# Dealing the modulation-row products of the third mixer out in pairs, and moving the first merge slabs and the second layer's first loads within the DMA queue

## The chip, the cores and the metric

The kernel runs on one core of one Trainium2 chip. The metric is the device time of one launch in microseconds (us), the median of several runs. Engines: PE (TensorE, matrix multiply), DVE (VectorE), ACT (ScalarE), POOL (GpSimd), SP (SyncE, which here only issues DMA transfers).

## The reference: what is computed

Two layers of a trunk are run over 640 tokens of width 1024 (128 of a context group, 512 of a sample group) with shared weights. A layer, cut to what matters:

```python
mod = silu(cond) @ ada_w + ada_b                    # one row of 6 x 1024 per group
sh1, sc1, g1, sh2, sc2, g2 = split(mod, 6)
h = x * (1 + sc1) + sh1
proj = h @ w_in                                     # 1024 x 9744
o = [gated_delta(...), retention(...), gla(...)]    # three mixers, each a scan in two directions
gates = sigmoid(merge).reshape(b, t, 3, 1024)       # merge: the last 3 x 1024 columns of proj
mixed = sum(gates * einsum('btnm,nmd->btnd', o, w_branch), axis=2)
x = layernorm(ALPHA * x + g1 * (mixed @ w_out))
h = x * (1 + sc2) + sh2
x = layernorm(ALPHA * x + g2 * peer(h))             # 8 heads x 16 gathered expert rows a token
```

All of it is in float32. The third mixer (`gla`) is a gated linear attention whose decay differs by column.

## The kernel before, in words

Tokens lie in five blocks of 128 (four of the sample group, one of the context). A layer goes through stages in order: `mods1` (modulate x, transpose into `hT`), then for each of the three mixers a projection stage, five turns (one block for each direction in each turn, the context block last) and an output stage; then `merge` (24 steps for each of two groups of blocks, A and B), `resid`, `peq` and the expert stages. Every engine runs its own program in order; stages hand over by semaphores that count marks.

**Weights in slabs.** Weight matrices pass through SBUF in slabs of 128 x 8 x 512 floats (2 MB; a branch slab half of that). Each slab has a fixed buffer (`s0`, `s1`, the ring halves `a0`, `a1` and others) and a place in the list `slabs_of_layer`. `load_slab` (L456 to 460) lets SP wait until the slab that held the buffer before is used up, then issues one transfer. SP works through its list in order, so a transfer that waits for a buffer holds up everything behind it.

**The modulation row in chunks.** The row `mod` of a layer is made in chunks of 512 columns. The first layer's first four chunks are made at the start. The other chunks of the first layer, and the second layer's first ones, are made in the turns of the first layer's third mixer (`IN_TURN`: 3, 3, 2, 2, 2 in its five turns), the rest in those of the second layer (2, 2, 2, 2, 0). For a chunk, PE multiplies `condT` (two columns of 128 stationary) with a slab of `ada_w`: eight accumulating products of 128 x 512 (`row_chunk`, L779 to 785; line 783). DVE adds the bias (`row_sum`, L1626), and SP stores the row to the scratch tensor `mod_scratch` (L472). All these chunk slabs share the one buffer `s0`: the load of the next is issued when the last of the eight products of the one before is done (semaphore `row_product`).

**A turn of the third mixer** on PE (`hg_turn`, L1058): KQ for each direction (L1065); the first chunk; then seven levels, each with four 128 x 128 matmuls for each direction (L1076). A second chunk follows level 1, a third follows level 3. After level 2 come four transposes a direction (L1084), after level 5 the state update of both directions (L965), and at the end the output (L958, L959). DVE's side (L1905 on): differences for level 0 to 2 (L1911, L1913, L1923), then in each level the products with q (L1942) that PE's level needs, and the masked copy of PE's scores (L1930); `row_sum` at the end of levels 1, 3 and 5. ACT takes exponentials between them (L1466), POOL multiplies with k (L2242). The first chunk uses PSUM bank `ps[3]`, the second `ps[7]`, the third `ps[3]` again; the update uses both, so PE waits until the chunks of the turn have been summed.

A product or a matmul of a level in float32 appears in the profile as two records; a chunk is a group "x16", a level of both directions "x16", KQ of both directions "x16".

**From the third mixer to the merge.** At the end of the turns SP loads the gate slab of the mixer's output (`hgg`), stores the last row and loads the first merge slab, which waits for the output stage's first gate. It then waits for that stage to be over (`hgo.join`) and issues x for the residual (L554), two norm rows (L477), six transfers of final states to the outputs (L558), the sub-keys (L560), and then the branch slab, the second merge slab and the second branch slab. A merge step on PE is eight matmuls with the merge slab (L1115) and four with the branch slab (L1123).

**The start of a layer.** SP loads the first two weight slabs, conv weights and other small parameters (L509 to 514), x (L519), six states (L522) and, as soon as they exist, the four modulation rows, each broadcast to 128 partitions (`load_mod`, L482). DVE's `modulate` (L1630, L1632) waits for x and for all four rows; PE's transposes (L794), the small matmuls with `wba` (L834) and the first projection (L775) follow.

Of the kernel before, what the change touches and what calls it, by code (L numbers as in the profile page):

```python
# [150 lines left out]
def trunk_program(nc, A, plan, debug=None):  # L151
    ctx = ExitStack()
    with ctx:
# [291 lines left out]
        def _(sp):  # L445
# [10 lines left out]
            def load_slab(l, name):  # L456
                _, kind, col, kc, buf, layer = slab_of[l, name]
                for before in slab_before[l, name]:
                    slab_free(sp, before)
                sp.dma_start(slab_at(l, name)[:, 0:kc, :], slab_src(kind, layer)[:, :, col:col + 512]).then_inc(slab_loaded[buf], 16)  # L460
# [44 lines left out]
            for l in range(DEPTH):  # L505
                names = slab_names[l]
                setup.join(sp)
                load_slab(l, names[0])
                sp.dma_start(rows[0:60, :], A["dn_conv_w"][bass.ds(l, 1)].rearrange("a k (b p) -> (a k b) p", p=P)).then_inc(params_loaded, 16)  # L509
# [4 lines left out]
                sp.dma_start(wba[:, :, :], slab_src("in", l)[:, :, C_BA:C_BA + 16], allow_slow_non_contiguous=True).then_inc(params_loaded, 16)  # L514
                load_slab(l, names[1])
                if l == 0:
                    sp.dma_start(EARLY_ROWS, A["ada_b"][bass.ds(0, 1), 0:EARLY * 512].partition_broadcast(GROUPS)
                                 .rearrange("p a n -> p (a n)")).then_inc(early_bias_loaded, 16)
                sp.dma_start(X, x_dram.rearrange("b p d -> p b d")).then_inc(x_loaded, 16)  # L519
                for m, name in enumerate(("state_delta", "state_ret", "state_hgrn")):  # L520
                    for d in DIRS:
                        sp.dma_start(heads(states[:, m, d, :]),  # L522
                                     A[name].rearrange("a l d h k v -> (a l) d k h v")[bass.ds(l, 1), d].rearrange("a k h v -> k (a h) v")
                                     ).then_inc(states_loaded, 16)
                first = names.index(("dn", 0))
                if l == 0:
# [4 lines left out]
                    sp.wait_ge(rows_stored, 16)  # L531
                for q in (0, 1):
                    for g in range(GROUPS):
                        load_mod(l, MOD[:, q, g, :], q, g, mods_1_loaded)
                late = chunk_no(l, 0, 0)
# [15 lines left out]
                store_row(l, len(CHUNKS[l]) - 1)  # L551
                load_slab(l, ("merge", "A", 0, 0))
                hgo.join(sp)
# [6 lines left out]
                sp.dma_start(rows[0:P, :], A["peer_subkeys"][bass.ds(l, 1)].rearrange("a s n k -> n (a s) k")).then_inc(params_loaded, 16)  # L560
                first_a = names.index(("merge", "A", 0, 0))
                for name in names[first_a + 1:first_a + 4]:
                    load_slab(l, name)
                sp.wait_ge(rows_stored, stored + 16)
# [193 lines left out]
        def _(pe):  # L758
# [20 lines left out]
            def row_chunk(l, i, out):  # L779

                need_slab(pe, l, ("row", i))
                for k in range(KC):
                    last = mm(out[0:GROUPS, :], condT[:, GROUPS * k:GROUPS * k + GROUPS], slab_at(l, ("row", i))[:, k, :],  # L783
                              start=(k == 0), stop=(k == KC - 1))
                last.then_inc(row_product, 1)

# [30 lines left out]
            for l in range(DEPTH):  # L817
# [5 lines left out]
                if l == 0:  # L823
                    for i in range(EARLY):
                        row_chunk(l, i, ps[4 + i])
                for b in range(NB):
# [222 lines left out]

                def late_chunk(n, i):  # L1050

                    if i < IN_TURN[l][n]:
                        no = chunk_no(l, n, i)
                        if i == 2:
                            pe.wait_ge(row_summed, no - 1)
                        row_chunk(l, no, ps[(3, 7, 3)[i]])

                def hg_turn(n):  # L1058
                    hg.pe.begin()
                    for d in DIRS:  # L1060
                        U = HGU[d]
                        B = U["ps"]
                        w(hg.act, ("kst", d))
                        for h in range(H):
                            last = mm(B[0][:, h * P:(h + 1) * P], U["kst"][:, h, :], HG["q"][:, h, block_cols(n, d)], start=True, stop=True)  # L1065
                        hg.pe.mark(last, ("KQ", d))
                    late_chunk(n, 0)
                    for lv in range(LEVELS):
                        for d in DIRS:
                            U = HGU[d]  # L1070
                            B = U["ps"]
                            w(hg.dve, ("XQ", lv, d))
                            w(hg.pool, ("XK", lv, d))
                            w(hg.dve, ("AT", lv - 2, d) if lv >= 2 else ("AT0", d))
                            for h in range(H):
                                last = mm(B[lv % 2][:, h * P:(h + 1) * P], U["XX"][:, lv % 4, h, :], U["XX"][:, lv % 4, h, :], start=True, stop=True)  # L1076
                            hg.pe.mark(last, ("A", lv, d))
                        if lv in (1, 3):
                            late_chunk(n, 1 if lv == 1 else 2)
                        if lv == 2:  # L1080
                            for d in DIRS:
                                w(hg.dve, ("khT", d))
                                for h in range(H):
                                    last = nc.tensor.transpose(HGU[d]["ps"][2][:, h * P:(h + 1) * P], HGU[d]["khT"][:, h, :], C["ident"])  # L1084
                                hg.pe.mark(last, ("ktok", d))
                        if lv == 5:
                            pe.wait_ge(row_summed, chunk_no(l, n, IN_TURN[l][n]))
                            for d in DIRS:
                                w(hg.act, ("khat", d))
                                update(hg, HGU[d], d, heads(block_of(VTOK, n, d)))  # L1090
                    for d in DIRS:
                        w(hg.dve, ("AT", LEVELS - 1, d))
                        w(hg.dve, ("qg", d))
                        output(hg, HGU[d], 2, d, heads(block_of(VTOK, n, d)))
                    turn_over(hg, pe, "pe")
# [489 lines left out]
        def _(dve):  # L1585
# [131 lines left out]
            for l in range(DEPTH):  # L1717
# [187 lines left out]
                def hg_turn(n):  # L1905
# [29 lines left out]
                    for lv in range(LEVELS):  # L1935
# [9 lines left out]
                        if lv == 1:  # L1945
                            for d in DIRS:
# [6 lines left out]
                                hg.dve.mark(tt(U["qg"], U["eG"], HG["q"][:, :, block_cols(n, d)], ALU.mult), ("qg", d))  # L1953
                        if lv % 2 == 1 and lv // 2 < IN_TURN[l][n]:
                            row_sum(l, chunk_no(l, n, lv // 2), ps[(3, 7, 3)[lv // 2]])
                    scores(LEVELS - 1)
# [372 lines left out]
```

## Time and profile before

| what | value |
|---|---|
| median of 3 runs | 6655.9 us (6647.66 to 6689.75) |
| profiled execution | 6667.5 us |
| span of that execution, first to last instruction | 6665.2 us |
| mean granted TensorE clock | 0.86 of full speed |
| PE, DVE, POOL, ACT busy | 69%, 64%, 46%, 18% of the span |
| third mixer's turns, first layer | 955 to 1221 us |
| third mixer's turns, second layer | 4276 to 4516 us |
| start of the second layer | 3358 to 3404 us |

Busy time is a share of the whole span, over stages with different limits; what an edit is worth is read in its own stage. In a row of the timeline stand the start, the time, the engine, the line, the operation with its tiles, the count, and in brackets how long the engine was idle before and what released it. "SPq" rows are transfers that SP issues; their time is that of issuing, not of the transfer.

### The profile page before, as it was taken

The numbers are of one execution on the slowest core, as the hardware profiler recorded it, in microseconds if no ns is written. First come the engines' busy times: TensorE is split into PE (matmuls) and PEld (weight loads), VectorE is DVE, ScalarE is ACT, GpSimd is POOL, SyncE is SP. The second block draws the span as 40 slices with busy tenths as digits, with TensorE's granted clock in tenths as the row PEclk, the third lists the DMA queues.
The fourth block names the chain that finished last, engine by engine and source line by source line (L and its number), as shares of the span: only waits on it lengthen the run. The fifth ranks groups of instructions, "written<-read, shape, count | busy, mean of one in ns | idle before, by whom it ended". The sixth has DMA issues, their size and how long they took to land. (4 is left out here: it accounts for less than half of the span.)

```text
span 6665.2 us, 53607 instructions
## 1 busy us (share of the span) xinstructions
PE 4610.6 (69%) x17649; PEld 2708.0 (41%) x17649; DVE 4242.6 (64%) x8313; ACT 1195.3 (18%) x2398; POOL 3086.2 (46%) x2828
## 2 busy tenths in 40 slices
PE   6989898898664708080868898978987655362617
PEld 3786545665222303030337855557642222120202
DVE  2551436339788797989435514471597788979883
ACT  1521132110111101010124211431101111010101
POOL 0000002117777777777700000130277777777775
PEclk8999999999887959595979999989998888686859
DMA  4001012349999999999930010124599999999998
GB/s 158 26 0 38 26 65 101 143 169 350 384 346 360 370 409 383 396 389 393 413 109 26 0 38 26 64 76 155 221 336 395 328 395 377 402 373 406 380 413 331
DMA packets 507350, 1627.70 MB, mean 244 GB/s; under 512 B 48337, under 2 KB 60775, under 8 KB 506935
## 3 DMA queue, kind: packets, MB, share of 16 engines
q0 software_dynamic: 368640, 1342.34, 52.1%
q1 hardware_dynamic: 138474, 282.46, 11.8%
q8 instruction: 119, 1.95, 0.1%
q14 instruction: 117, 0.95, 0.0%
HBM read 1605.65 MB, written 21.59 MB: 244 GB/s over the span
## 5 line engine op out<-in xcount | busy, mean ns | idle before, releaser
L1195 PE MATMUL ps<-slab,arena 128*128 128x512 f32 x744 | 355.5, 617 | 670.6 <-DMA slab<-in_peer_v,peer_idxs 665.4
L1195 PE MATMUL ps<-arena 128*128 128x512 f32 x1128 | 532.1, 607 | 72.9 <-DMA arena<-in_peer_v,peer_idxs 53.2
L775 PE MATMUL ps<-hT,slab 128*128 128x512 f32 (+1 forms) x2048 | 569.0, 440 | 6.1 <-DVE arena L1701 6.1
L1195 PE MATMUL ps<-states,arena 128*128 128x512 f32 x792 | 375.4, 614 | 264.4 <-DMA states<-in_peer_v,peer_idxs 192.3
L2287 POOL DMA_INDIRECT arena<-in_peer_u,peer_idxs x400 | 475.1, 1188 | 169.0 <-issue 99.6
L1540 ACT ACTIVATE arena<-consts,arena 128x128 f32<-128x128 f32 x800 | 313.6, 400 | 1255.1 <-PE ps L1195 1250.8
L2134 DVE CUSTOM_DVE_ANT_0 arena<-arena 128x1024 f32<-128x1024 f32 x400 | 494.3, 1243 | 25.0 <-DMA arena<-in_peer_u,peer_idxs 21.9
L1195 PEld LDWEIGHTS ps<-slab,arena 128*128 128x128 f32 x744 | 135.7, 194 | 886.5 <-issue 823.5
L2242 POOL TENSOR_TENSOR slab<-slab,arena 128x256 f32<-128x256 f32 x140 | 161.7, 1181 | 706.5 <-ACT slab L1466 706.5
L2287 POOL DMA_INDIRECT states<-in_peer_u,peer_idxs x300 | 353.9, 1180 | 267.6 <-PE ps L1151 151.5
L1195 PE MATMUL ps<-hT,arena 128*128 128x512 f32 x456 | 217.8, 616 | 375.5 <-DMA hT<-in_peer_v,peer_idxs 373.8
L2287 POOL DMA_INDIRECT arena<-in_peer_v,peer_idxs x400 | 413.6, 1034 | 133.8 <-issue 92.1
L2216 POOL TENSOR_TENSOR arena<-arena,consts 128x512 f32<-128x512 f32 x20 | 29.2, 1459 | 913.9 <-DVE arena L1782 860.8
L1115 PE MATMUL ps<-hT,slab 128*128 128x256 f32 (+1 forms) x1536 | 433.1, 435 | 3.0 <-DVE arena L1701 3.0
L775 PEld LDWEIGHTS ps<-hT,slab 128*128 128x128 f32 x2048 | 315.1, 193 | 258.6 <-issue 258.6
L2134 DVE CUSTOM_DVE_ANT_0 states<-states,arena 128x1024 f32<-128x1024 f32 x300 | 369.2, 1234 | 57.6 <-DMA states<-in_peer_u,peer_idxs 51.4
L2134 DVE CUSTOM_DVE_ANT_0 slab<-slab,arena 128x1024 f32<-128x1024 f32 x296 | 361.9, 1224 | 35.9 <-DMA slab<-in_peer_u,peer_idxs 24.8
L2287 POOL DMA_INDIRECT states<-in_peer_v,peer_idxs x300 | 318.7, 1062 | 99.5 <-issue 72.9
L1195 PEld LDWEIGHTS ps<-arena 128*128 128x128 f32 x1128 | 199.2, 190 | 403.3 <-issue 315.4
L2287 POOL DMA_INDIRECT slab<-in_peer_u,peer_idxs x296 | 308.0, 1041 | 90.3 <-issue 90.0
L1115 PEld LDWEIGHTS ps<-hT,slab 128*128 128x128 f32 x1536 | 295.3, 192 | 126.2 <-issue 5.0
L1195 PEld LDWEIGHTS ps<-states,arena 128*128 128x128 f32 x792 | 145.5, 194 | 491.9 <-issue 400.1
(316 smaller groups left out, 9299.0 us busy)
## 6 DMA issues: line engine op xcount, KB each, us to landing
slab<-in_w_in SPq DMA_DIRECT2D x50, 2048.0 KB, 7.9
slab<-in_ada_w SPq DMA_DIRECT2D x24, 2048.0 KB, 8.1
arena<-in_w_branch SPq DMA_DIRECT2D x24, 1024.0 KB, 12.0
arena<-mod_scratch SPq DMA_DIRECT2D x36, 512.0 KB, 11.3
slab<-in_w_out SPq DMA_DIRECT2D x8, 2048.0 KB, 12.2
slab<-in_peer_wq SPq DMA_DIRECT2D x6, 2048.0 KB, 17.8
x_scratch<-arena SPq DMA_DIRECT2D x16, 512.0 KB, 5.6
arena<-in_peer_u,peer_idxs POOLq DMA_INDIRECT x400, 7.1
```

The lines of the kernel that those rows point to most:

```text
L775: last = mm(bank(i0 + c, part), wt[:, k, c * P:(c + 1) * P], hT[:, k, t0:t0 + tn], start=(k == 0), stop=(k == KC - 1))
L1115: last = mm(ps[i % 2][:, 0:tn], slab_at(l, ("merge", g, m, hf))[:, k, c * P:(c + 1) * P], hT[:, k, t0:t0 + tn], start=(k == 0), stop=(k == ...
L1195: last = mm(ps[4 + half][:, :], diag[i % DIAGS], row(e, 1, j)[:, 512 * half:512 * half + 512], start=(i == 0), stop=(j == PE_SLOTS[-1]))
L1540: fn(diag[i % DIAGS], C["ident"], ACT.Copy, scale=PK["coef"][:, j:j + 1]).then_inc(diag_ready, 1)
L2134: v.tensor_tensor_reduce(out=row(e, 0, j), in0=row(e, 0, j), in1=h_block(e), scale=1.0, scalar=0.0, op0=ALU.mult, op1=ALU.add, accum_out=P ...
L2216: dn.pool.mark(g_.tensor_tensor(U["GRm"], U["GRm"], bc_mid(C[f"neg{d}"], H), ALU.add), ("GRm", d))
L2242: hg.pool.mark(g_.tensor_tensor(x, x, halves4(HG["k"][:, H * d:H * d + H, block_cols(n, d)], lv, d), ALU.mult), ("XK", lv, d))
L2287: g_.indirect_dma_start(out=row(e, table, j), out_offset=None, in_=rows_of, in_offset=bass.IndirectOffsetOnAxis(ap=PKU["idxs"][:, e * SLOT ...
```

## The change

- **Chunks in pairs.** `row_chunk` becomes a generator that yields after each of its first seven products. A new function `late_products` is called at numbered points of a turn: point 0 and 1 after KQ of direction 0 and 1, point 2 + 2 x level + direction after each half level. The first chunk starts at point 0, the second at 5 (after level 1, direction 1), the third at 10 (after level 4, direction 0); each advances by two products at four points in a row.
- **Row sums.** DVE sums the chunks at the end of levels 1, 4 and 6 (before: 1, 3 and 5).
- **Update.** PE does the state update after level 6 (before: after level 5).
- **First merge slabs.** The branch slab, the second merge slab and the second branch slab of group A are issued right behind the first merge slab, ahead of `hgo.join` and what follows it.
- **Second layer's first loads.** The small parameters come first, then x, the four modulation rows, the first two slabs and then the states. In the first layer the order stays.

```diff
             for l in range(DEPTH):
                 names = slab_names[l]
                 setup.join(sp)
-                load_slab(l, names[0])
+                first = names.index(("dn", 0))
+
+                def load_mods_1():
+                    for q in (0, 1):
+                        for g in range(GROUPS):
+                            load_mod(l, MOD[:, q, g, :], q, g, mods_1_loaded)
+                if l == 0:
+                    load_slab(l, names[0])
...
-                load_slab(l, names[1])
                 if l == 0:
+                    load_slab(l, names[1])
...
                 sp.dma_start(X, x_dram.rearrange("b p d -> p b d")).then_inc(x_loaded, 16)
+                if l > 0:
+                    load_mods_1()
+                    load_slab(l, names[0])
+                    load_slab(l, names[1])
                 for m, name in enumerate(("state_delta", "state_ret", "state_hgrn")):
...
-                for q in (0, 1):
-                    for g in range(GROUPS):
-                        load_mod(l, MOD[:, q, g, :], q, g, mods_1_loaded)
+                    load_mods_1()
...
                 load_slab(l, "hgg")
                 store_row(l, len(CHUNKS[l]) - 1)
-                load_slab(l, ("merge", "A", 0, 0))
+                first_a = names.index(("merge", "A", 0, 0))
+                for name in names[first_a:first_a + 4]:
+                    load_slab(l, name)
                 hgo.join(sp)
...
-                first_a = names.index(("merge", "A", 0, 0))
-                for name in names[first_a + 1:first_a + 4]:
-                    load_slab(l, name)
                 sp.wait_ge(rows_stored, stored + 16)
...
                 for k in range(KC):
                     last = mm(out[0:GROUPS, :], condT[:, GROUPS * k:GROUPS * k + GROUPS], slab_at(l, ("row", i))[:, k, :],
                               start=(k == 0), stop=(k == KC - 1))
+                    if k < KC - 1:
+                        yield
                 last.then_inc(row_product, 1)
...
-                def late_chunk(n, i):
-
-                    if i < IN_TURN[l][n]:
-                        no = chunk_no(l, n, i)
-                        if i == 2:
-                            pe.wait_ge(row_summed, no - 1)
-                        row_chunk(l, no, ps[(3, 7, 3)[i]])
+                CHUNK_POINTS = (0, 5, 10)
+
+                def late_products(n, running, point):
+
+                    for i in range(IN_TURN[l][n]):
+                        start = CHUNK_POINTS[i]
+                        if point == start:
+                            no = chunk_no(l, n, i)
+                            if i == 2:
+                                pe.wait_ge(row_summed, no - 1)
+                            running.append(row_chunk(l, no, ps[(3, 7, 3)[i]]))
+                        if start <= point < start + 4:
+                            next(running[i], None)
+                            next(running[i], None)
...
                         hg.pe.mark(last, ("KQ", d))
-                    late_chunk(n, 0)
+                        late_products(n, running, d)
                     for lv in range(LEVELS):
...
                             hg.pe.mark(last, ("A", lv, d))
-                        if lv in (1, 3):
-                            late_chunk(n, 1 if lv == 1 else 2)
+                            late_products(n, running, 2 + 2 * lv + d)
...
-                        if lv == 5:
+                        if lv == 6:
                             pe.wait_ge(row_summed, chunk_no(l, n, IN_TURN[l][n]))
...
-                        if lv % 2 == 1 and lv // 2 < IN_TURN[l][n]:
-                            row_sum(l, chunk_no(l, n, lv // 2), ps[(3, 7, 3)[lv // 2]])
+                        for i, after in enumerate((1, 4, 6)):
+                            if lv == after and i < IN_TURN[l][n]:
+                                row_sum(l, chunk_no(l, n, i), ps[(3, 7, 3)[i]])
```

## Rows read from the trace of the kernel before

**Rows 1.** The first line of the page of the whole execution.

```profile
span 6665.2 us, 53607 instructions
```

**Rows 2.** Windows, a line a turn: us, then busy us of each engine, clock, DMA.

```profile
4425.00:4473.30 48.30, 39.90 (x217) 25.42 (x217) 36.95 (x61) 14.30 (x37) 16.34 (x14) 0.89 0.25 88
4473.30:4516.50 43.20, 27.18 (x184) 25.88 (x184) 36.54 (x58) 12.96 (x34) 13.64 (x14) 0.83 0.00 1
sum 506.50, PE 399.56 PEld 256.58 DVE 369.74 ACT 145.03 POOL 161.66; mean PE 39.96 PEld 25.66 DVE 36.97 ACT 14.50 POOL 16.17
```

**Rows 3.** Timeline of the second layer's fourth turn, of PE, SP and DVE.

```profile
4425.00 3.79 PE L1065 MATMUL ps<-arena 128*128 128x128 f32 x16 [5.33 <-ACT arena L1455]
...
4428.72 7.65 PE L783 MATMUL ps<-slab,small 128*2 128x512 f32 x16
...
4436.39 0.39 SPq L460 DMA_DIRECT2D slab<-in_ada_w  x1
...
4439.07 2.05 PE L1076 MATMUL ps<-slab 128*128 128x128 f32 x16 [0.73 <-DVE slab L1942]
...
4444.11 8.47 PE L783 MATMUL ps<-slab,small 128*2 128x512 f32 x16 [2.99 <-DMA slab<-in_ada_w]
...
4453.78 0.73 DVE L1930 COPY_PREDICATED arena<-level_mask,ps 128x512 f32<-128x512 uint8 x1 [5.08 <-PE ps L1076]
...
4457.56 3.96 PE L1076 MATMUL ps<-slab 128*128 128x128 f32 x32 [0.33 <-DVE slab L1942]
...
4465.10 0.49 PE L958 MATMUL ps<-arena 128*128 128x128 f32 x2
```

**Rows 4.** Timeline of the turn without chunks, PE and DVE.

```profile
4473.29 3.78 PE L1065 MATMUL ps<-arena 128*128 128x128 f32 x16 [4.35 <-ACT arena L1455]
...
4477.10 0.69 DVE L1913 TENSOR_TENSOR arena<-ps,consts 128x512 f32<-128x512 f32 x1 [0.42 <-PE ps L1065]
...
4484.39 5.56 PE L1076 MATMUL ps<-slab 128*128 128x128 f32 x32 [7.32 <-DVE slab L1942]
```

**Rows 5.** Timeline of the first layer's first turn, second and third chunk.

```profile
973.85 7.03 PE L783 MATMUL ps<-slab,small 128*2 128x512 f32 x16 [2.70 <-DMA slab<-in_ada_w]
...
980.91 0.39 SPq L460 DMA_DIRECT2D slab<-in_ada_w  x1
...
988.77 8.72 PE L783 MATMUL ps<-slab,small 128*2 128x512 f32 x16 [3.25 <-DMA slab<-in_ada_w]
```

**Rows 6.** Windows, the stretch of KQ in the turn of rows 3.

```profile
4425.00:4428.70 3.70, 3.70 (x16) 3.49 (x16) 1.29 (x2) 1.76 (x4) 0.00 (x0) 0.50 0.00 0
```

**Rows 7.** Timeline of the merge's first steps, second layer (4556 on) and first layer.

```profile
4556.50 5.27 PE L1115 MATMUL ps<-hT,slab 128*128 128x256 f32 x16 [1.52 <-DVE arena L1701]
...
4566.54 0.49 SPq L460 DMA_DIRECT2D arena<-in_w_branch  x1
...
4572.48 3.78 PE L1123 MATMUL ps<-arena 128*128 128x256 f32 x8 [10.71 <-DMA arena<-in_w_branch]
...
4579.86 1.89 PE L1123 MATMUL ps<-arena 128*128 128x256 f32 x8
...
1278.95 3.78 PE L1123 MATMUL ps<-arena 128*128 128x256 f32 x8 [10.95 <-DMA arena<-in_w_branch]
```

**Rows 8.** Timeline of the second layer's start, SP's issues and DVE's first work.

```profile
3369.19 0.39 SPq L460 DMA_DIRECT2D slab<-in_w_in  x1
...
3375.09 3.96 SPq L519 DMA_DIRECT2D arena<-x_scratch  x1
...
3393.19 2.35 SPq L482 DMA_DIRECT2D arena<-mod_scratch  x4
...
3403.75 1.22 DVE L1630 TENSOR_TENSOR arena<-arena 128x1024 f32<-128x1024 f32 x1 [22.55 <-DMA arena<-mod_scratch]
```

**Rows 9.** Windows within the second layer's first transfers.

```profile
3384.00:3388.00 4.00, 0.00 (x0) 0.00 (x0) 0.00 (x0) 0.00 (x0) 0.00 (x0) 0.50 1.02 413
...
3396.00:3400.00 4.00, 0.00 (x0) 0.00 (x0) 0.00 (x0) 0.00 (x0) 0.00 (x0) 0.50 0.99 247
```

More of the change, by code:

```diff
@@ L524, in _ @@
                                      ).then_inc(states_loaded, 16)
-                first = names.index(("dn", 0))
                 if l == 0:
@@ L824, in _ @@
                     for i in range(EARLY):
-                        row_chunk(l, i, ps[4 + i])
+                        for _ in row_chunk(l, i, ps[4 + i]):
+                            pass
                 for b in range(NB):
@@ L1048, in _ @@
                 hgp.join(pe)
-                def late_chunk(n, i):
-                    if i < IN_TURN[l][n]:
-                        no = chunk_no(l, n, i)
-                        if i == 2:
-                            pe.wait_ge(row_summed, no - 1)
-                        row_chunk(l, no, ps[(3, 7, 3)[i]])
+                CHUNK_POINTS = (0, 5, 10)
[10 more added lines that the diff above has]
+                            next(running[i], None)
                 def hg_turn(n):
+                    running = []
                     hg.pe.begin()
```

## The prediction, made blind

> **What bounds the kernel now.** The profiled execution spans 6665.2 us [rows 1] and took 6667.5 us in all, 11.6 us above the median of the three runs (6655.9 us); the sum below is made on this execution and its result added to the median. I read first the windows of the ten turns of the third mixer, then the timeline of one turn, then the two other places that the diff touches.
>
> The windows give each turn a line [rows 2]. The reader is to see that no engine fills a turn: PE 39.9, DVE 37.0 of 48.3 us in the turn at 4425.0, and that the one turn without chunks of the modulation row (4473.3, 43.2 us) is only 5 us shorter than this one, which has two chunks. So of these chunks, 7 to 8 us of PE work each, about two thirds are hidden already. The nine turns with chunks take 506.5 - 43.2 = 463.3 us.
>
> The timeline of the turn at 4425.0 shows how [rows 3]. PE does the KQ matmuls (3.79), then the first chunk (7.65), and only then could level 0 run, at 4436.29. In the turn without chunks PE does nothing in that place, and level 0 starts 11.1 us after KQ all the same (4473.29 to 4484.39, idle 7.32, released by DVE) [rows 4]: DVE's differences set that time, and the first chunk is free. At 4436.39, as the first chunk ends, SP issues the load of the next slab into the one buffer s0. Level 1 ends at 4441.1, PE waits 2.99 us, and the second chunk starts at 4444.11, 7.72 us after the load was issued. From there PE works through (8.47, levels 2 to 6, update, output from 4465.10). So the chain of a turn is: DVE to level 0, end of the first chunk, a load of 7.7 us, the second chunk, and 21.0 us from its start to the output. What counts is **when the first chunk ends**, since that frees s0.
>
> **The change part by part.**
>
> *Products in twos, first chunk.* Two of its eight products now stand between KQ of direction 0 and KQ of direction 1. At full clock a whole chunk takes 7.03 [rows 5], a pair of products 1.76. DVE works in order and needs KQ of direction 1 before its differences (in the turn without chunks it waits 0.42 us for it already [rows 4]). A cold start (granted clock 0.50 in the stretch of KQ, the lower level of 1.2 GHz [rows 6]) costs 3.79 for KQ instead of 2.05 for as many matmuls of a level [rows 3], 1.74, and 0 to 0.6 in the chunk behind (7.03 to 7.65) [rows 3, 5]; I take the middle, 2.05 for one. Its last 0.3 now falls on the pair. So KQ ends 1.76 + 0.3 = 2.1 later, at 5.9 after its start, and level 0 starts at 13.2 instead of 11.1. The second pair lies beside DVE's differences and costs nothing. The last two pairs now stand behind level 0's two halves: 2.05 + 3.52 = 5.6. PE has by then idled for 13.2 - 5.9 - 1.8 = 5.5 us, which before the first chunk filled, so one more cold start of 2.05 falls here. The chunk ends at 13.2 + 5.6 + 2.05 = 20.8 after KQ's start, against 11.4 at 4436.39: **9.4 later**. Floor: no cold start at all, 1.76 + 5.6 behind 11.1 = 18.5, 7.0 later. Ceiling: all of it at half clock, 3.5 behind 11.1 and 11.2 = 25.8, 14.4 later.
>
> *The load and the second chunk.* The load of s0 can't be issued before that end, so its 7.7 us follow, and PE, which still takes its instructions in order, stands at the first pair of the second chunk from the end of level 1 on: some 6 us of idle where 2.99 stood. Behind it are levels 2 to 6. From there on the same matmuls follow as before, in another order. The eight products run among levels 2 and 3; DVE's share is hidden (it waited 0.33 before level 4 [rows 3]). The cold start here was 0 to 1.4 (7.03 to 8.47) and is 2.05 now: with the mean and the 0.33, +0.3 to +1; I take 0.3. So **+9.7 a turn**, nine turns: 87 us.
>
> *Third chunk.* Two turns have one. Its load starts when the second ends (980.91 to 988.77, 7.86 us [rows 5]), and levels 2 and 3 with the transposes, 5.0 us between the end of the second chunk, 4452.58, and 4457.56 [rows 3], lay beside it. Now all but the last half level stand ahead of the second's end, and half a level 4 comes into the wait: 5 - 2 = +3 a turn, +6.
>
> *Update behind level 6.* It stood between levels 5 and 6, and PE worked from 4457.56 to the output at 4465.10 [rows 3]; the order changes, the sum doesn't: 0. It has as many matmuls as a level; if its place behind level 6 left PE idle elsewhere, it would cost a level's 2.05 us a turn, 20 in ten. *Row sums at later levels:* DVE does them as before, each behind a chunk that has ended; only the sum of a third chunk can wait for the last pair, 1.76, in two turns; 0 to 4, taken as 0.
>
> *First merge slabs.* At 4556.50 the first gate matmuls run; then PE sits idle for 10.71 us (10.95 in the first layer) until the branch slab lands, which SP issued at 4566.54 behind the residual, norm, six state and key transfers [rows 7]. After the change SP issues that load, the second gate slab and second branch slab ahead of those, as soon as the buffers are free, while PE is still on the mixer's gate product. The wait goes. With it goes the cold branch matmul, 3.78 against 1.89. 10.71 + 1.89 = 12.6 and 10.95 + 1.89 = 12.8: **-26** with 0.3 for the next gate step. What is late next is nothing for eight steps of PE: the transfers that are moved back by three issues are needed by the residual behind 24 steps. Bounds -21 (the idle alone) and -27.
>
> *Second layer's first loads.* DVE's first work of the layer waits until 3403.75 for the modulation rows, idle 22.55 us [rows 8]. SP issued these four at 3393.19, behind two slabs of 2 MB (the first at 3369.19), X (3375.09) and six states. The transfers run one behind another at 413 GB/s for the slabs and X and at 247 for the small rows [rows 9]. Taken from ahead of them: 4.2 MB at 413, 10.2 us, and six states of 0.26 MB at 247, 6.4 us: 16.6. But the parameters' own small transfers, which ran under the first slab, now stand open: SP needs 3375.09 - 3369.19 = 5.9 us to get to X, less the two slab issues some 3; I take **-13**. Bounds -6 (X and the rows slowed as before) and -17. Late next are the slabs: 4.2 MB behind the rows, landed some 10 us later, when PE is still at the transposes and the small matmuls ahead of them; the states are needed a whole projection later.
>
> *Sum:* +87 + 6 - 26 - 13 = **+54 us**; 6667.5 becomes 6721 in the profile, the median 6710.
>
> **The rivals.**
>
> *A, faster: the chunks vanish.* The pairs fill PE's idle places and each turn comes down to the turn without chunks, 43.2: 463.3 - 9 x 43.2 = -74.5, with -39 for the loads, 6542. For it: PE is busy 39.9 of 48.3 us [rows 2]. Against it: 2.99 us idle before the second chunk is a wait for s0, and dealing holds s0 longer. It decides from the point where the second slab has landed by the end of level 1; its load would have to be issued 7.7 us before that, and the first chunk ends only one level before it.
>
> *B, neutral turns.* DVE's time, not PE's, would set the turn, so that the later load hides: only the queue moves count, -39: 6617. For it: DVE is busy 37.0 of 48.3 us [rows 2]. Against it: DVE stands idle 5.08 us at the second chunk's end already, waiting for PE [rows 3].
>
> *C, slower: the clock stays low.* After the two pauses the engine starts cold each time; if all of the dealt stretch stays at half rate, the ceiling of 14.4 a turn holds: 9 x 14.4 + 6 - 39 = +97, 6753. For it: granted clock 0.83 over the turn with most idle [rows 2]. Against: the chunk behind KQ mostly runs at full rate. The Trainium skill (TensorE: Matmul & The Clock Gate, "HAM oscillation — how this bites in real kernels") advises doing all K-tiles of a tile before a wait for a DMA, so that the clock doesn't fall, which speaks against dealing a chunk out; the turns here agree as far as the start after a pause is the slow one (3.79 against 2.05).
>
> *D, the queue moves give nothing.* If both waits are ended by another transfer than the one moved up, +93 stays: 6749. For it: the first wait of the layer has several semaphores. Against: PE's 10.71 us is put down to the branch slab, and its issue stands 5.9 us before its end.
>
> **How the numbers follow.** Forecast 0.66, A 0.04, B 0.08, C 0.14, D 0.08. The forecast's own range: 7.5 to 11.5 a turn with the loads at -44 to -30, that is +30 to +80, 6686 to 6736. For 8 in 10 the range must take in C and D and leave out A and B: 6650 to 6755, which reaches down for turns below the floor and for runs of the kernel that differ by some 40 us. A measurement here can tell about 1% from no change, 66.6 us. Slower by over 1%: C, most of D, and the top of the forecast (over 11 us a turn), 0.14 + 0.07 + 0.09 = 0.30. Faster by over 1%: A and a little, 0.05. The rest 0.65.
>
> **What would show it.** Right: SP's loads for the second chunk about 9 us later after KQ; PE's wait before it 6 us instead of 3; turns with two chunks some 10 us longer than before, with three some 13; KQ of direction 1 some 2 us later; no idle before the first branch matmul; DVE's first modulation about 21 us after SP's first issue of the second layer instead of 34.6. Wrong: turns of under 50 us, or PE's wait for s0 gone; then the second chunk does not hang on the first one's end as I read it.

## The result, and the profile after

The changed kernel takes 6748.7 us (median of 4 runs, 6745.73 to 6761.38) against 6671.5 us (4 runs, 6647.66 to 6689.75): ratio 1.0121, 95% interval 1.008 to 1.0163, 77 us slower. The forecast was +54 us. The profiled execution took 6748.9 us, against 6667.5 [rows 1].

```profile
span 6746.7 us, 53607 instructions
```

The windows of the ten turns, from one KQ start to the next (the turn that answers to the one of [rows 2], then the turn without chunks, then the sum over all ten):

```profile
4492.44:4553.00 60.56, 44.59 (x216) 26.05 (x216) 36.47 (x61) 14.25 (x37) 15.02 (x14) 0.84 0.20 70
4553.00:4593.70 40.70, 27.47 (x184) 26.37 (x185) 35.23 (x58) 12.74 (x34) 13.74 (x14) 0.75 0.00 1
...
sum 616.62, PE 443.99 PEld 262.79 DVE 364.21 ACT 144.18 POOL 149.01; mean PE 44.40 PEld 26.28 DVE 36.42 ACT 14.42 POOL 14.90
```

The turns took 616.6 us where they took 506.5 [rows 2]: +110, against a forecast of +93. PE is busy 444.0 us in them instead of 399.6, with the same matmuls: 44 us of the loss is work that takes longer, for the most part because more of it runs at the lower clock, and the rest is idle time.

The timeline of that turn, PE and SP, answers to [rows 3]:

```profile
4492.44 2.08 PE L1083 MATMUL ps<-arena 128*128 128x128 f32 x8 [5.33 <-ACT arena L1472]
4494.45 3.30 PE L790 MATMUL ps<-slab,small 128*2 128x512 f32 x4
4497.68 1.16 PE L1083 MATMUL ps<-arena 128*128 128x128 f32 x8
4498.77 1.88 PE L790 MATMUL ps<-slab,small 128*2 128x512 f32 x4
4506.16 2.07 PE L1094 MATMUL ps<-slab 128*128 128x128 f32 x8 [5.51 <-DVE slab L1959]
4508.16 3.27 PE L790 MATMUL ps<-slab,small 128*2 128x512 f32 x4
4511.36 1.16 PE L1094 MATMUL ps<-slab 128*128 128x128 f32 x8
4512.45 1.88 PE L790 MATMUL ps<-slab,small 128*2 128x512 f32 x4
...
4514.36 0.39 SPq L460 DMA_DIRECT2D slab<-in_ada_w  x1
...
4522.42 3.57 PE L790 MATMUL ps<-slab,small 128*2 128x512 f32 x4 [6.11 <-DMA slab<-in_ada_w]
4525.92 2.08 PE L1094 MATMUL ps<-slab 128*128 128x128 f32 x8
4527.93 1.93 PE L790 MATMUL ps<-slab,small 128*2 128x512 f32 x4
4529.79 1.16 PE L1094 MATMUL ps<-slab 128*128 128x128 f32 x8
...
4553.00 3.78 PE L1083 MATMUL ps<-arena 128*128 128x128 f32 x16 [4.35 <-ACT arena L1472]
```

The chain is the one forecast. The first pair parts the two KQ; level 0 starts 13.7 us after KQ; the last two pairs follow its halves; only then, 21.9 us after KQ (before: 11.4), can SP issue the load of s0; PE waits 6.11 us (before: 2.99) and starts the second chunk 8.1 us after that issue. Three times in the turn PE comes out of a pause of 5 to 6 us, and each time the first half level or KQ takes 2.07 or 2.08 instead of 1.16 and the first pair 3.27 to 3.57 instead of 1.88. The window of the third shows the clock (0.50 in the column behind POOL, the lower of the two levels):

```profile
4522.40:4528.00 5.60, 5.58 (x13) 2.19 (x14) 0.00 (x0) 0.00 (x0) 0.00 (x0) 0.50 0.00 0
```

The merge's start, SP and PE, second layer, answers to [rows 7]:

```profile
4632.01 0.58 SPq L460 DMA_DIRECT2D arena<-in_w_branch  x1
...
4636.70 5.38 PE L1132 MATMUL ps<-hT,slab 128*128 128x256 f32 x16 [1.55 <-DVE arena L1718]
4641.91 1.89 PE L1140 MATMUL ps<-arena 128*128 128x256 f32 x8
...
4647.09 1.89 PE L1140 MATMUL ps<-arena 128*128 128x256 f32 x8
...
4764.53 25.99 PE L1155 MATMUL ps<-slab,arena 128*128 128x512 f32 x60 [1.59 <-POOL arena L2276]
```

The branch slab is issued 4.7 us ahead of the first gate matmul instead of 10 us behind it; the second step's branch matmul runs 10.4 us after the first gate (before: 4579.86 - 4556.50 = 23.4), and no idle stands before the first. The gain is kept: from that gate to the multiplication with `w_out` (last row) it is 127.8 us, in the kernel before 140.8 (from 4556.50 [rows 7] to this row):

```profile
4697.30 27.71 PE L1138 MATMUL ps<-slab,arena 128*128 128x512 f32 x64 [1.59 <-POOL arena L2258]
```

The second layer's start, SP and DVE, answers to [rows 8]:

```profile
3421.57 0.36 SPq L516 DMA_DIRECT2D rows<-in_dn_conv_w  x1
...
3424.73 2.73 SPq L482 DMA_DIRECT2D arena<-mod_scratch  x4
...
3427.50 8.15 SPq L460 DMA_DIRECT2D slab<-in_w_in  x2
...
3439.18 1.23 DVE L1647 TENSOR_TENSOR arena<-arena 128x1024 f32<-128x1024 f32 x1 [11.10 <-DMA arena<-mod_scratch]
```

DVE begins 17.6 us after SP's first issue, before 34.6. So the places of the diff account for +110 - 26 - 17 = +67 of the 81 us between the two profiled executions. The traces show where the other 14 lie: from the second layer's first `w_out` matmul to the end of the span it is 1982.2 us in the changed kernel and 1967.9 in the kernel before. The diff changes nothing there, and over the fourteen profiled executions of this document that stretch takes 1967.9 to 2002.1 us, so this difference is within what one such stretch varies by.

### The profile page after: what moved, and what is told of

Read it like the earlier page. It is cut to its first block and busy times, and to the rows that moved or that the text cites. A ratio compares the mean times of both kernels' runs of the same rounds, so it can differ in the third digit from the quotient of the medians.

```text
span 6746.7 us, 53607 instructions
## 1 busy us (share of the span) xinstructions
PE 4649.4 (69%) x17649; PEld 2706.1 (40%) x17649; DVE 4237.3 (63%) x8313; ACT 1194.6 (18%) x2398; POOL 3085.3 (46%) x2828
## 5 line engine op out<-in xcount | busy, mean ns | idle before, releaser
L2152 DVE CUSTOM_DVE_ANT_0 arena<-arena 128x1024 f32<-128x1024 f32 x400 | 494.8, 1243 | 34.6 <-DMA arena<-in_peer_u,peer_idxs 30.6
## 6 DMA issues: line engine op xcount, KB each, us to landing
slab<-in_w_out SPq DMA_DIRECT2D x8, 2048.0 KB, 10.6
```

The lines of the kernel that those rows point to most:

```text
L2152: v.tensor_tensor_reduce(out=row(e, 0, j), in0=row(e, 0, j), in1=h_block(e), scale=1.0, scalar=0.0, op0=ALU.mult, op1=ALU.add, accum_out=P ...
```

## The experiments

**First set: do the parts add, and which piece of the dealing costs?** The theory: everything lost hangs on the time at which the first chunk ends, since that holds s0. The rival: the dealing costs by itself (pieces, pauses), wherever the chunk ends.

*e1_queue_only*, the two moves in the queue without the dealing:

```diff
+                if l > 0:
+                    load_mods_1()
+                    load_slab(l, names[0])
+                    load_slab(l, names[1])
...
+                for name in names[first_a:first_a + 4]:
+                    load_slab(l, name)
                 hgo.join(sp)
```

> The kernel before with the two moves in SP's queue alone (first merge slabs, second layer's first loads); the turns as before. If the two moves are worth what the profile of the changed kernel shows (idle before the first branch matmul gone in both layers, 12.8 each; DVE's first modulation 17.0 us nearer to SP's first issue of the layer): -43 us, ratio to before about 0.9935, turns of two chunks at 46 to 51 us. If something else is late there (rival D of the prediction): within 10 us of before, ratio 0.998 to 1.001.

Measured: 6637.2 against 6674.0 us, ratio 0.9942 [0.9924, 0.996]. The queue moves gain 37 us alone, so D is out; this run's theory gave -43.

*e2_deal_only*, the dealing, row sums and update without the moves:

```diff
+                        late_products(n, running, d)
...
+                            late_products(n, running, 2 + 2 * lv + d)
...
-                        if lv == 5:
+                        if lv == 6:
```

> The kernel before with the dealt products, the later row sums and the later update, SP's queue as before. If the gain and the cost of the change simply add: the turns cost what they cost in the changed kernel, +113 in the nine turns with chunks and -2 in the one without, so +110 us, ratio to before about 1.0165. If the turns owe part of it to the moved loads, less: 1.012 or below.

Measured: 6792.8, ratio 1.0184 [1.0151, 1.0217], +119 us by the medians. +119 and -37 make +82, the whole change +77: the two parts add, as far as the spread lets one tell.

*e3_first_whole*, the changed kernel with its first chunk in one piece behind KQ of direction 1; the others still in pairs:

```diff
-                CHUNK_POINTS = (0, 5, 10)
+                CHUNK_POINTS = (1, 5, 10)
...
-                        if start <= point < start + 4:
-                            next(running[i], None)
-                            next(running[i], None)
+                        if start <= point < start + (1 if i == 0 else 4):
+                            for _ in range(8 if i == 0 else 2):
+                                next(running[i], None)
```

> The changed kernel, but the first chunk of a turn runs whole behind KQ of both directions, as before the change; second and third chunk stay dealt out in pairs. Theory (a late end of the first chunk holds s0): the first chunk ends 11 to 12 us after KQ's start instead of 21.5, PE's wait before the second falls from 6 to about 3 us, turns of two chunks come to 49 to 51 us, the time to about 0.994 to 0.997 of before. Rival (pairs between the levels cost by themselves, wherever s0 is free): only the delay of KQ goes, 2 us a turn, the turns stay at 57 to 59 and the time at 1.008 of before.

Measured: 6643.0, ratio 0.9955 [0.9941, 0.9969]. This edit of the schedule is worth 106 us. The second layer's third turn on PE:

```profile
4335.70 3.78 PE L1083 MATMUL ps<-arena 128*128 128x128 f32 x16 [5.34 <-ACT arena L1472]
4339.41 7.47 PE L790 MATMUL ps<-slab,small 128*2 128x512 f32 x16
4346.82 2.05 PE L1094 MATMUL ps<-slab 128*128 128x128 f32 x16
4349.76 2.05 PE L1094 MATMUL ps<-slab 128*128 128x128 f32 x16 [0.89 <-DVE slab L1959]
4355.02 3.57 PE L790 MATMUL ps<-slab,small 128*2 128x512 f32 x4 [3.21 <-DMA slab<-in_ada_w]
```

The chunk ends 11.2 us after KQ, level 0 follows at once, and the wait is back at 3.21. The theory held, though this run alone can't tell the hold of s0 from the place of the pieces, since both go with it. The turns sum to 508.8 us, where those of e1 sum to 497.7 and those of the kernel before, with the same schedule as e1, to 506.5 [rows 2]: whether the other two chunks are dealt out for nothing stays open here.

*e4_kq_free*, four products behind both KQ, the rest behind the halves of level 0:

```diff
-                CHUNK_POINTS = (0, 5, 10)
+                CHUNK_POINTS = (1, 5, 10)
...
-                        if start <= point < start + 4:
+                        if start <= point < start + (3 if i == 0 else 4):
+                            for _ in range(4 if i == 0 and point == 1 else 2):
```

> The changed kernel, but the first four products of the first chunk run behind KQ of both directions instead of two behind each; the last four stay behind level 0's halves. Theory: DVE's differences, and with them level 0, wait for KQ of direction 1, so the first chunk's end comes 2 to 3 us earlier (about 19 instead of 21.5), the turn 2 to 3 us shorter, nine turns -18 to -27 us, ratio to before about 1.008. Rival (that pair is hidden behind DVE): the turn unchanged, ratio 1.012.

Measured: 6722.9, ratio 1.007 [1.0046, 1.0095]. One turn on PE:

```profile
4353.16 3.78 PE L1083 MATMUL ps<-arena 128*128 128x128 f32 x16 [5.56 <-ACT arena L1472]
4356.87 3.99 PE L790 MATMUL ps<-slab,small 128*2 128x512 f32 x8
4364.26 1.86 PE L1094 MATMUL ps<-slab 128*128 128x128 f32 x8 [3.40 <-DVE slab L1959]
4366.06 2.80 PE L790 MATMUL ps<-slab,small 128*2 128x512 f32 x4
...
4369.87 1.88 PE L790 MATMUL ps<-slab,small 128*2 128x512 f32 x4
```

With KQ whole, level 0 starts 11.1 us after KQ, as in the kernel before; that and a shorter pause bring the chunk's end to 18.6 us, 3 earlier than in the changed kernel. What stays is the pairs behind level 0.

**Second set: the update, and the hold itself.** If s0's hold is the cost, the cure is to give it back earlier. The slab is loaded in two halves, the first as soon as four products of the chunk before are done.

*e5_update_only*, the kernel before with one line changed:

```diff
-                        if lv == 5:
+                        if lv == 6:
```

> The kernel before with one edit: the state update behind level 6 instead of level 5. The turn without chunks took 43.2 us before and 40.7 in the changed kernel. If that is the update's place, this kernel shows 40.7 there; in turns with chunks, whose tail is PE work end to end, 0 to -1. In all -3 to -10 us, ratio 0.9985 to 0.9995, which the measurement may not tell from no change. As forecast blind (only the order changes): 0, and that turn stays at 43.2. Rival: every turn gains 2.5, -25 us, ratio 0.996.

Measured: 6672.7 against 6673.5, ratio 1.0001 [0.9984, 1.0019]: no gain. The turn without chunks takes 43.0 us here, as in the kernel before (43.2), so the 40.7 of the changed kernel is not the update's place.

*e6_after_halves*, the changed kernel, and *e7_queue_halves*, that of e1 with whole chunks, both with half loads:

```diff
+            def load_row(l, i):
...
+                for part in (0, 1):
+                    for before in slab_before[l, ("row", i)]:
+                        if part == 0 and before[0] == "row":
+                            sp.wait_ge(half_product, before[1] + 1)
+                        else:
+                            slab_free(sp, before)
+                    ks = slice(4 * part, 4 * part + 4)
+                    sp.dma_start(slab_at(l, ("row", i))[:, ks, :], slab_src(kind, layer)[:, ks, col:col + 512]
+                                 ).then_inc(slab_loaded[buf] if part else half_loaded, 16)
...
+                if i >= late:
+                    pe.wait_ge(half_loaded, 16 * (i - late + 1))
                 for k in range(KC):
+                    if k == 4 and i >= late:
+                        need_slab(pe, l, ("row", i))
                     last = mm(out[0:GROUPS, :], condT[:, GROUPS * k:GROUPS * k + GROUPS], slab_at(l, ("row", i))[:, k, :],
                               start=(k == 0), stop=(k == KC - 1))
+                    if k == 3:
+                        last.then_inc(half_product, 1)
```

> The changed kernel, but each chunk's slab comes in two loads of four products' weights each; the first half is loaded as soon as the first four products of the chunk before are done. The dealing stays as it is. Theory (the dealt first chunk costs because it holds s0): PE's 6 us wait before the second and third chunk goes with its cold start, turns of two chunks from 60.6 to 51 to 54 us, of three from 75 to 57 to 62, the nine turns -75 to -95, ratio to before 0.996 to 0.999. Rival (dealing itself costs): the turns stay above 57, ratio above 1.006.

> The kernel before with the two moves in SP's queue and the chunk slabs in two loads as in the run above; chunks whole, as before. Theory: the first half lands before level 1 ends, so PE's wait of 2.4 to 4.1 us before the second and third chunks goes, and its cold start of about 1.4: 11 places of 3 to 5 us, -33 to -55 against the two moves alone, turns of two chunks at 44 to 46, ratio to before 0.986 to 0.990. Rival (DVE sets the turn): -10 at most against the two moves alone, ratio 0.993.

Measured: e6 6663.2, ratio 0.9962 [0.9938, 0.9987]; e7 6582.3, ratio **0.9856** [0.9828, 0.9884]. One turn of e6 on PE:

```profile
4346.81 2.08 PE L1106 MATMUL ps<-arena 128*128 128x128 f32 x8 [5.34 <-ACT arena L1495]
4348.81 3.57 PE L811 MATMUL ps<-slab,small 128*2 128x512 f32 x4
...
4361.17 2.07 PE L1117 MATMUL ps<-slab 128*128 128x128 f32 x8 [5.51 <-DVE slab L1982]
4363.17 3.57 PE L811 MATMUL ps<-slab,small 128*2 128x512 f32 x4
...
4371.59 1.88 PE L811 MATMUL ps<-slab,small 128*2 128x512 f32 x4
...
4400.50 1.86 PE L1106 MATMUL ps<-arena 128*128 128x128 f32 x7 [5.33 <-ACT arena L1495]
```

and one of e7, PE and SP:

```profile
4294.80 3.76 PE L1095 MATMUL ps<-arena 128*128 128x128 f32 x16 [5.34 <-ACT arena L1485]
4298.49 7.03 PE L811 MATMUL ps<-slab,small 128*2 128x512 f32 x16
4302.12 3.82 SPq L474 DMA_DIRECT2D slab<-in_ada_w  x2
...
4310.82 7.03 PE L811 MATMUL ps<-slab,small 128*2 128x512 f32 x16
...
4339.51 1.86 PE L1095 MATMUL ps<-arena 128*128 128x128 f32 x7 [5.33 <-ACT arena L1485]
```

The windows over the ten turns of e1, e6 and e7, in this order:

```profile
sum 497.72, PE 392.23 PEld 253.19 DVE 370.58 ACT 144.83 POOL 162.63; mean PE 39.22 PEld 25.32 DVE 37.06 ACT 14.48 POOL 16.26
sum 524.74, PE 415.42 PEld 253.39 DVE 365.04 ACT 144.51 POOL 149.07; mean PE 41.54 PEld 25.34 DVE 36.50 ACT 14.45 POOL 14.91
sum 450.26, PE 378.45 PEld 251.97 DVE 369.21 ACT 144.73 POOL 162.70; mean PE 37.85 PEld 25.20 DVE 36.92 ACT 14.47 POOL 16.27
```

No wait for a slab is left in e6 or e7, and in both the theory held. In e7 the first half load is issued 7.3 us after KQ, the second chunk starts at 16.0, and the turn takes 44.7 us. In e6 the second chunk starts at 24.8 and the turn takes 53.7: even with the buffer given back early, delayed KQ and pairs behind level 0 at the lower clock cost 9 us. The tails from the second chunk to the next KQ are alike, 28.9 and 28.7. So the hold is only a part of what dealing costs. With whole slabs the dealing lengthens the ten turns by 119 us (616.6 against e1's 497.7); with half loads, where no slab is late, it still lengthens them by 74 (524.7 against 450.3).

*e8_queue_halves_upd*, e7 with the update behind level 6:

```diff
-                        if lv == 5:
+                        if lv == 6:
```

> As the run above, with the state update behind level 6. If the update's place gains only where PE isn't busy to the end: -2.5 in the turn without chunks and 0 to -2 in the others, which have come nearer to it, -3 to -15, ratio 0.984 to 0.989. Rival: no gain, as the run above.

Measured: 6581.0, ratio 0.9851 [0.982, 0.9882]: no difference to e7, as in e5.

**Third set: the second and third chunk, and the two moves one by one.**

*e9_first_whole_halves*, the schedule of e3 with half loads, beside *e10_queue_halves_again*, the kernel of e7 unchanged:

```diff
+                CHUNK_POINTS = (1, 5, 10)
...
+                        if start <= point < start + (1 if i == 0 else 4):
+                            for _ in range(8 if i == 0 else 2):
+                                next(running[i], None)
```

> The changed kernel with slabs in two loads and the first chunk whole behind KQ; only second and third chunks dealt in pairs. It asks what dealing costs or brings where no slab is late. Theory (dealing hurts in the first chunk alone, by KQ's delay and the pairs behind level 0): PE idles between the levels behind level 1, so a second chunk in pairs costs nothing: turns of two chunks 43 to 45 us as in the kernel with whole chunks and two loads, which runs beside it here, ratio of the two 0.998 to 1.002. Rival (pairs cost wherever they stand): 2 us a turn or more, ratio 1.003 or above. Rival (pairs hide better than a block): 1 us a turn less, 0.998.

> The kernel with the two moves in the queue, whole chunks and two loads a slab once more, beside the run above on the same chip: 0.984 to 0.988 of before.

Measured: e9 6609.9, ratio 0.9921 [0.9896, 0.9945]; e10 6579.3, ratio 0.9878 [0.9854, 0.9902]. The theory that the late chunks are dealt out for nothing fell, and the rival (2 us a turn or more) held: the ratio of the two medians is 1.005. A turn of e9 on PE, from the first pair of its second chunk:

```profile
4282.86 1.88 PE L811 MATMUL ps<-slab,small 128*2 128x512 f32 x4
4287.13 1.16 PE L1117 MATMUL ps<-slab 128*128 128x128 f32 x8 [2.40 <-DVE slab L1982]
4288.22 1.88 PE L811 MATMUL ps<-slab,small 128*2 128x512 f32 x4
```

and the same place in e10:

```profile
4259.99 7.03 PE L811 MATMUL ps<-slab,small 128*2 128x512 f32 x16
4266.95 2.05 PE L1106 MATMUL ps<-slab 128*128 128x128 f32 x16
```

DVE needs some 4 us between level 1 and level 2. A whole chunk covers them; a pair covers 1.8, and PE then stands 2.4 us. That idle of 2.38 to 2.40 is in each of the nine turns of e9 and in none of e10; with it, the tail is 31.4 instead of 28.7 in the turns shown. The ten turns sum to 487.0 us in e9 and 453.0 in e10: nine times 2.4 is 22 of these 34 us, and in six of the nine turns the work behind that idle is also slower. In the changed kernel it is hidden, since there the wait for the slab covers DVE's work.

*e11_merge_only* and *e12_loads_only*, each move alone:

```diff
+                for name in names[first_a:first_a + 4]:
+                    load_slab(l, name)
                 hgo.join(sp)
```

```diff
+                if l > 0:
+                    load_mods_1()
+                    load_slab(l, names[0])
+                    load_slab(l, names[1])
```

> The kernel before with only the first merge slabs moved up. Theory: 12.8 us in each layer, -26, ratio to before 0.996; no idle before the first branch matmul. Rival (another transfer becomes late): 0.999 or above.

> The kernel before with only the second layer's first loads in their new order. Theory: as in the changed kernel 17 us, from 34.6 to 17.6 between SP's first issue and DVE's first modulation, ratio to before 0.9975. By the blind forecast: -13, 0.998. Rival (the first slab is late instead): 0.9995 or above, with PE idle for a slab before the first projection.

Measured: e11 6648.2 against 6670.6, ratio 0.9974 [0.9962, 0.9986]; e12 6653.1, ratio 0.9978 [0.9963, 0.9994]. Both gain. For e11 the interval (9 to 25 us) ends just short of the 26 us that the trace shows at the merge: in its profile the stretch from the first gate to `w_out` is 127.7 us in the first layer, 13.1 less than before. Whether the last microseconds are given back somewhere or lie in the spread between runs, these runs don't tell.

## Why the prediction was right in kind and too small

- **The size**: +77 lies in the forecast's own range of +30 to +80, near its upper end. The measured 6748.7 lies above that range as it was stated in absolute time (6686 to 6736), since the kernel before measured 6671.5 beside it and not 6655.9; it lies in the wider range, 6650 to 6755, which reached up for C and D. That it equals D's 6749 is chance: D's cause is not there.
- **What bounds a turn**: right for these two kernels. The chain of first chunk's end, load, second chunk was shown by e3 (end early: wait back to 3 us, 106 us gained) and e7 (buffer given back early: wait gone, 55 us more than e1). But e6 shows that the end of the first chunk is not all that counts: with s0 given back early, a turn still starts its second chunk 8.8 us later than in e7, since KQ ends 3.3 later and the last pairs stand on PE's own chain behind the halves of level 0, no longer beside DVE's differences.
- **First chunk's end, 9.4 later**: 10.4 in the mean of the nine turns (21.5 against 11.1). Step by step in the turn shown: KQ of direction 1 ends 6.4 us after KQ's start, forecast 5.9; level 0 starts at 13.7, forecast 13.2; from there to the chunk's end 8.2, forecast 7.65. The shape is right. Mis-sized are two terms: the pair, taken as 1.76, which measures 1.88, and the cold start (the first work after a pause, at the lower clock), taken as 2.05. In this turn it costs (2.07 - 1.16) + (3.27 - 1.88) = 2.3 at level 0, as much at KQ, and (2.08 - 1.16) + (3.57 - 1.88) = 2.6 at the second chunk.
- **The second chunk, +0.3 for the tail**: +1.3 (mean 29.65 to 30.98 from its start to the next KQ). This is the step with the largest relative error: it set the cold start at 2.05 and took off most of it as paid already in the kernel before. After a wait of 6 us instead of 3 it costs 2.5 to 2.8 in eight of the nine turns and 1.4 in one. In the seven turns with two chunks the first chunk ends 10.6 later in the mean, the stretch from there to the second chunk's start is 0.2 shorter (8.0 against 8.2), and the tail is 1.3 longer: such a turn is 11.8 longer (10.4 to 14.1), not 9.7.
- **Third chunk, +3**: too small. The two turns grew by 15.2 each, forecast 12.7. Their second chunk starts 8.3 and 10.4 later; the rest, 7.0 and 4.9, lies behind that point, where the forecast had 3.3.
- **Update and row sums at nothing**: right for the update, by e5 and e8. The row sums were not tried alone; in the changed kernel PE starts the update, which needs them, without a wait in all ten turns.
- **Merge slabs, -26**: right in place and size, 13.0 in either layer.
- **First loads, -13**: -17 in the profile, the forecast's bound on that side. The 3 us taken off for the small parameters' transfers do not show: the gain is all of the 16.6 counted for the transfers ahead. e12 alone gave 15 us by its ratio.
- **The rivals**: A and B fell with the turns at 60 us. C's ceiling was not reached, though the error went its way: between the pauses pairs take 1.88, at the full clock. D fell by e1.
- The Trainium skill (TensorE: Matmul & The Clock Gate, "HAM oscillation — how this bites in real kernels") advises, for matmuls with few rows, doing all K-tiles of a tile before waiting for a DMA, so that PE stays at the full clock. The traces agree: with the first chunk whole PE is busy 402.1 us in the ten turns of e3, and 444.0 in the changed kernel with the same matmuls, and the granted clock over the second layer's third turn is 0.87 against 0.83. The turns of e3 are shorter by more than that, 108 us (508.8 against 616.6).

## What to carry to other kernels

Before work is dealt out into an engine's idle gaps, look at what the work holds while it is being done: here a 2 MB buffer was held 10 us longer a turn, and its next load stood on the chain. Look also at what the work covered where it stood: the whole first chunk lay beside DVE's differences, while its pairs, dealt out, delay KQ and stand on PE's own chain behind level 0; with the hold gone, 74 of the 119 us stayed. Idle time beside a chain is filled for nothing only if the pieces stay beside the chain and the one that ends last frees nothing that someone waits for. The gain that dealing was after lay in the opposite move: work in one piece, as early as possible, and the buffer given back by halves (6582 and 6579 us in two sets of runs, faster than both kernels: 1.2 to 1.4% below the kernel before).

## What the runs showed of the hardware that was not expected

- A cold start after 5 to 6 us of idle costs 2.3 to 2.6 us in the turn shown (granted clock 0.50 over 5.6 us of nearly unbroken work). Over the nine turns of the changed kernel its mean is 2.2 at level 0 and 2.5 at the second chunk, more than the 2.05 read from KQ and a level, with single ones from 1.4 to 2.8. In e3 the first pair of the second chunk took 2.58 to 3.57 after 3.2 to 3.8 us of idle, and 1.88, as without a pause, after 2.3 to 3.1; in e9, after 2.4, the half level took 1.16 to 1.99.
- The turn without chunks took 40.7 us at a granted clock of 0.75 in the changed kernel and 43.2 at 0.83 in the kernel before, and 40.9 and 42.8 us in e7 and e10, which are one program. A low clock does not make it longer; what sets it is open.
